# Summing the squares of the residual on TensorE, tile by tile in PSUM, in a fused two-block transformer kernel

## The edit

The squares of each residual tile go straight to TensorE: after the products of tile k, `sum_squares` multiplies each block of the squares by a column of ones and adds it in PSUM onto the sums of the tiles before. GpSimd's additions and its `accp` go; a buffer of squares is free once TensorE has read it, and the eighth group itself signals that the sums are there. The rest is the same.

```diff
--- before.py
+++ after.py
@@ -84,6 +84,7 @@
 
 SQ = {name: KD * n for n, name in enumerate(("post1", "post1f", "ln", "post2", "post2f"))}
 SQP = {name: KD * n for n, name in enumerate(("pre1", "pre1f", "pre2", "pre2f"))}
+SQPU = {name: (KD - 1) * n for n, name in enumerate(SQP)}
 
 NORMS = {"pre1": (L1 // 6, 6), "post1": (N1 // 6, 6), "pre1f": (N1 // 6, 6), "post1f": (P, QB), "pre2": (P, QB),
          "ln": (P, QB), "post2": (P, QB), "pre2f": (P, QB), "post2f": (P, QB)}
@@ -147,7 +148,6 @@
         ident = put("ident", [P, P])
         sq = put("sq", [P, 2, L1])
         acc = put("acc", [P, L1])
-        accp = put("accp", [P, L1])
         rstd = put("rstd", [P, L1])
         tmp = put("tmp", [P, 2, L1])
         stage = put("stage", [P, 2, 544])
@@ -355,17 +355,6 @@
             pool.wait_ge(set_up, 9)
             pool.tensor_copy(ident_r[:, :], ident[:, :]).then_inc(set_up, 1)
 
-            def add_squares_of_res(name, width):
-
-                for k in range(KD):
-                    pool.wait_ge(sqp_ready, SQP[name] + k + 1)
-                    if k == 0:
-                        pool.tensor_copy(accp[:, 0:width], sq[:, 0, 0:width]).then_inc(sqp_used, 1)
-                    else:
-                        pool.wait_ge(sqp_used, SQP[name] + k)
-                        pool.tensor_tensor(accp[:, 0:width], accp[:, 0:width], sq[:, k % 2, 0:width], ALU.add) \
-                            .then_inc(sqp_used, 1)
-
             def taps_of(m):
 
                 row, product, src = work[:, m % 2 + 2, 0:SEQ], tmp[:, 1, 0:SEQ], cin2[:, m, :]
@@ -381,8 +370,6 @@
                     pool.wait_ge(pool_products, t + (TAPS - 1) * (m - V_CONV))
                     pool.tensor_tensor(row, row, product, ALU.add).then_inc(pool_taps, 1)
 
-            add_squares_of_res("pre1", L1)
-
             pool.wait_ge(bias_copied, NG)
             for g in range(NG):
                 pool.dma_start(bias_dram[g * HEADS:(g + 1) * HEADS, :],
@@ -397,12 +384,9 @@
                 pool.dma_start(bias_copies[n], bass.AP(bias_dram.tensor, n * BIAS_W, [[0, P], [1, BIAS_W]])) \
                     .then_inc(bias_spread, 16)
             pool.wait_ge(bias_spread, 16 * NG * HEADS)
-            add_squares_of_res("pre1f", N1)
-            add_squares_of_res("pre2", SEQ)
             pool.wait_ge(glu_done, 1)
             for m in range(V_CONV, KD):
                 taps_of(m)
-            add_squares_of_res("pre2f", SEQ)
 
             pool.wait_ge(rstd_ready, 6)
             for k in range(1, KD, 2):
@@ -454,8 +438,8 @@
                             last.then_inc(w_used, 1)
                     if k >= lag:
                         last = three_passes(1, 1, k - lag, k - lag, operand, spans, k == lag, k == KD + lag - 1)
-                    if norm is not None and k == KD + 0:
-                        sum_channels(norm, accp)
+                    if norm is not None and k < KD:
+                        sum_squares(norm, k)
                     if norm is not None and k == KD + 1:
                         spread_inverse(norm)
                 last.then_inc(w_used, 1)
@@ -488,14 +472,20 @@
             def sum_channels(name, src):
 
                 w, blocks = NORMS[name]
-                if src is accp:
-                    pe.wait_ge(sqp_used, SQP[name] + KD)
-                else:
-                    pe.wait_ge(sq_used, 2 + SQ[name] + KD)
+                pe.wait_ge(sq_used, 2 + SQ[name] + KD)
                 for b in range(blocks):
                     last = pe.matmul(ps[0:w, SUMS, b:b + 1], src[:, b * w:(b + 1) * w], ones[:, 0:1],
                                      start=True, stop=True)
                 last.then_inc(sums_ready, 1)
+
+            def sum_squares(name, k):
+
+                w, blocks = NORMS[name]
+                pe.wait_ge(sqp_ready, SQP[name] + k + 1)
+                for b in range(blocks):
+                    last = pe.matmul(ps[0:w, SUMS, b:b + 1], sq[:, k % 2, b * w:(b + 1) * w], ones[:, 0:1],
+                                     start=(k == 0 and b == 0), stop=(k == KD - 1), skip_group_check=True)
+                last.then_inc(sums_ready if k == KD - 1 else sqp_used, 1)
 
             def spread_inverse(name):
 
@@ -728,7 +718,7 @@
                     if landed is not None and k < 2:
                         w_to_hi(0, k)
                     if k >= 2:
-                        act.wait_ge(sqp_used, SQP[name] + k - 1)
+                        act.wait_ge(sqp_used, SQPU[name] + k - 1)
                     act.activation(sq[:, k % 2, 0:b - a], res[:, k, a:b], ACT.Square).then_inc(sqp_ready, 1)
                 act.preload_act_table(ACT.Sqrt)
                 piece_used(phase, 0)
```

## The program it belongs to

```python
def rmsnorm(x, g):
    var = jnp.mean(x * x, axis=-1, keepdims=True)
    return x * lax.rsqrt(var + RMS_EPS) * g

h   = rmsnorm(h_res, g_mix_pre);   proj = h @ w_in          # "pre1"
h_res = h_res + rmsnorm(mix_out, g_mix_post)
h2  = rmsnorm(h_res, g_ffn_pre);   up = conv(h2 @ w_up)     # "pre1f"
...
x   = x + rmsnorm(ffn_out, g_ffn_post)
h   = rms_norm(x, norm_mix_pre);   proj = h @ w_in_2        # "pre2"
...
h   = rms_norm(x, norm_ffn_pre);   u = h @ w_up_2           # "pre2f"
```

## Where the time went without the edit

| | |
|---|---|
| time, median of 3 | 1793.09 us (1789.38 to 1793.33) |
| span of the profiled execution | 1789.0 us |
| busy: TensorE products | 1665.6 us (93%) |
| busy: VectorE | 1186.0 us (66%) |
| busy: ScalarE | 557.9 us (31%) |
| busy: GpSimd | 245.7 us (14%) |
| GpSimd's squares: copies (L363), additions (L366) | 4, median 1122 ns; 28, median 1594 ns |
| TensorE's waits for VectorE's low part (L1031) in the stretch of pre1, pre1f, pre2, pre2f | 0.9, 8.5, 7.7, 7.7 us |
| product of `accp` and ones (L496) | 40 instructions, 2 for each block |

### Its profile

The page is one execution under the profiler, slowest core; times in us unless marked ns, Lnnn a source line. Parts: engine busy times, 40 slices in busy tenths (PEclk is TensorE's granted clock), DMA queues, the critical chain, the costliest instruction groups (busy, mean ns, idle before and its releaser), DMA issues.

```text
span 1789.0 us, 26042 instructions
## 1 busy us (share of the span) xinstructions
PE 1665.6 (93%) x9386; PEld 1444.1 (81%) x9386; DVE 1186.0 (66%) x1490; ACT 557.9 (31%) x719; POOL 245.7 (14%) x191
## 2 busy tenths in 40 slices
PE   7999999799999999799767799999999899999996
PEld 6999999699999888587546678888777688888885
DVE  5334464688888522656999998845563888888324
ACT  4223233422222222422112233456533422222221
POOL 3010000200000000202888800000000200000001
PEclk9999999799999999799888899999999799999998
DMA  4342212122222233122111112222222122222332
GB/s 145 121 149 94 82 61 92 47 88 89 94 94 92 96 106 106 47 94 97 59 47 47 62 61 96 86 71 71 87 89 94 50 97 97 95 95 94 99 103 80
DMA packets 44844, 155.40 MB, mean 87 GB/s; under 512 B 5338, under 2 KB 5850, under 8 KB 44800
## 3 DMA queue, kind: packets, MB, share of 16 engines
q1 hardware_dynamic: 41760, 147.26, 24.8%
q0 software_dynamic: 1312, 4.91, 0.9%
q10 hardware_dynamic: 1728, 2.62, 0.5%
HBM read 152.65 MB, written 6.06 MB: 89 GB/s over the span
## 4 chain that ended last, share of the span: by engine, by line
PE 81%; DVE 16%; ACT 2%; issue 1%; DMA 0%; DVEq 0%; SPq 0%; ACTq 0%
PE ps L421 76%; DVE work L1340 8%; DVE wlo L1003 2%; DVE res L1060 1%; PE ps L648 1%; DVE xl L1031 1%; PE ps L629 1%; PE ps L507 1%; DVE tmp L1055 1%; PE ps L591 1%; ACT whi L692 1%; PE ps L636 0%; DVE probs L1355 0%; DVE probs L1369 0%; DVE small L1360 0%
## 5 line engine op out<-in xcount | busy, mean ns | idle before, releaser
L421 PE MATMUL ps<-xh,whi 128*128 128x258 f32 (+2 forms) x2048 | 593.6, 338 | 72.1 <-DVE wlo L1003 44.3
L421 PE MATMUL ps<-xl,whi 128*128 128x258 f32 (+2 forms) x2048 | 584.1, 334 | 0.0
L421 PE MATMUL ps<-xh,wlo 128*128 128x258 f32 (+2 forms) x2048 | 583.1, 333 | 0.0
L1003 DVE TENSOR_TENSOR wlo<-raw,whi 128x1024 fp32r<-128x1024 f32 x270 | 347.1, 1286 | 235.4 <-ACT whi L692 235.0
L692 ACT ACTIVATE whi<-raw 128x1024 fp32r<-128x1024 f32 x272 | 288.0, 1059 | 661.2 <-PE ps L421 660.2
L421 PEld LDWEIGHTS ps<-xh,whi 128*128 128x128 f32 x2048 | 353.0, 193 | 122.3 <-DVE wlo L1003 48.9
L421 PEld LDWEIGHTS ps<-xh,wlo 128*128 128x128 f32 x2048 | 352.4, 193 | 37.4
L421 PEld LDWEIGHTS ps<-xl,whi 128*128 128x128 f32 x2048 | 353.1, 193 | 36.4 <-issue 1.0
L1340 DVE SCALAR_TENSOR_TENSOR work<-cin,vecs,work 128x512 f32<-128x512 f32 x180 | 204.4, 1135 | 5.2
L421 PE MATMUL ps<-fl,whi 128*128 128x512 f32 x352 | 137.0, 389 | 0.0
L421 PE MATMUL ps<-fh,whi 128*128 128x512 f32 x352 | 137.0, 389 | 0.0
(11 more groups left out here) (184 smaller groups left out, 1734.1 us busy)
## 6 DMA issues: line engine op xcount, KB each, us to landing
raw<-w_dram SPq DMA_DIRECT2D x272, 512.0 KB, 3.3
bias_copies_dram<-bias_rows_dram POOLq DMA_DIRECT2D x12, 320.0 KB, 4.0
res<-x_dram SPq DMA_DIRECT2D x8, 264.0 KB, 7.2
bias<-bias_copies_dram ACTq DMA_DIRECT2D x8, 256.0 KB, 2.9
out_dram<-res SPq DMA_DIRECT2D x8, 256.0 KB, 2.0
dftp<-dftp_dram POOLq DMA_DIRECT2D x1, 550.7 KB, 5.0
bias<-bias_copies_dram ACTq DMA_DIRECT2D x4, 128.0 KB, 2.1
vecs<-vec_dram SPq DMA_DIRECT2D x1, 364.0 KB, 7.8
```

The source lines that it names most:

```text
L421: last = pe.matmul(ps[:, 2 * pair + h, 0:b - a], w[:, slot, cols], xx[:, k, a:b], start=start and n == 0, stop=stop and n == 2)
L1003: dve.tensor_tensor(wlo[:, slot, :], raw[:, slot, :], whi[:, slot, :].bitcast(F32), ALU.subtract).then_inc(w_split, 1)
```

## Measured

The edit cost 2.0% of the run time.

The changed kernel took 1824.99 us (median; 1824.02 to 1832.41) against 1792.49 us: ratio 1.0196, 95% interval 1.0174 to 1.0218. It is slower, by 32.5 us. The profiled execution took 1825.27 us with a span of 1823.1 us.

What follows compares the result with a forecast made beforehand. In the four norm stretches TensorE was taken as the bound, with waits for VectorE's low part between. The terms 32 - 14 - 10 - 1 gave +7 us, so 1800 us, between 1789 and 1812.

Steps and rivals of the forecast that it cites:

- added TensorE time: Four norms: 28 more groups of one-column products cost TensorE 24 us at full clock, some 8 us more at 0.50: 32 us.
- gaps filled: TensorE's waits for VectorE between the first two tiles' products: groups fill 4 to 5 us in three stretches, about 1 in the first.
- operands and clock that come sooner: Four norms: with GpSimd silent operands come sooner, and denser TensorE may reach the full clock sooner: perhaps 10 us saved.
- the spreading: Before the spreading in the norms: the wait for the inverse root goes, saving 1 us.
- the direction: Whole kernel: slower, by +7 us in sum; chance 0.53 of being slower by over 0.3%.
- the price of one group: Square sums on TensorE: 0.81 us for four blocks at full clock, about 0.9 us for six, about twice that at 0.50.
- step one: First two tiles of each norm: TensorE, packed more densely, may reach the full clock sooner; within the perhaps 10 us saved.
- its worse side: Later groups of the norms: one-column products may not lift the clock, which stays at 0.50: 1810 us; no chance given.
- step two: VectorE's product takes 0.74 us without GpSimd's addition, 1.77 us beside it, so operands come some 4 us sooner per norm.

## Review

### Why the prediction was wrong

The prediction was 1800 us (1789 to 1812), slower by 7 us: added TensorE time 32 us, less 14 us of gaps filled, less 10 us for operands and clock that come sooner, less 1 us at the spreading. The kernel took 1825.0 us, slower by 32.5 us.

**The main cause.** The groups of one-column products, put between the tiles, hold TensorE's clock at its low level. With the 28 added groups left out the kernel took 1780.0 us, so they cost 45 us, 1.6 us each. With wide products of about the same length in the same places (1.70 us at the low clock against 1.56 us, 0.93 us at the full one against 0.81 us) it took 1792.5 us: 12.5 us more than without groups, which is their work less the waits they fill and the earlier clock. The difference, 32.5 us, is as large as the whole loss; the rest nearly cancels, these 12.5 us against the 9.7 us by which the kernel without groups is faster than the kernel before beside it (1789.7 us), the moved tensors already in it. In the fourth norm the wide ones had the granted clock at 0.99 from 4 us after the start on; with the one-column ones it stayed at 0.50 for 24 us, in which TensorE was busy without a pause. The traces give the same size another way: the 28 groups added 42.1 us on TensorE, where at the full clock (0.81 to 0.89 us each) they are 23.7 us, and the three-pass products of the four stretches took 66.6 us, waits left out, against 55.0 us in the kernel without groups. That is 30 us.

What it is about these products stays open. They have one moving column and are plain float32; the wide ones had 258 to 512 columns and were fp32r, and no run changes one of the two alone.

**Right: the direction, the price of one group, and the gaps.** Four blocks take 0.81 us at the full clock before and after. A group of six blocks took 0.87 to 0.89 us where 0.9 was put, and the low level about doubles both. TensorE's waits for VectorE's low part went from 24.8 to 10.8 us, the 14 us foreseen.

**Wrong step one: the full clock comes sooner because TensorE is packed more densely.** It came later. The prediction counted two or three groups per norm at the low clock; 23 of the 32 ran there (5, 5, 7 and 6), and so did 8, 8, 12 and 10 of each norm's 16 three-pass products of the first two tiles, 1 to 4 more per norm than before. Term by term, over the four stretches:

| term | predicted, us | in the traces, us |
|---|---|---|
| groups on TensorE | +32 | +42.1 |
| waits between the tiles | -14 | -14.3 |
| operands and clock sooner: three-pass products | -10 | +0.4 |
| spreading | -1 | -0.4 |
| sum, four norms | +7 | +27.9 |

The +0.4 us is two things that cancel: nine more of the three-pass products at the low clock, 0.6 us each, and short gaps that the record of waits doesn't hold. With the 6.7 us of the down projections (below) and 0.5 us less elsewhere the profiled span grew by 34.1 us. The fourth norm shows it in full, from its first product to the end of its spreading: 1391.06 to 1413.85 before, 1415.98 to 1444.90 after, 6.1 us more:

| fourth norm | us |
|---|---|
| groups: 6 x 1.56 + 1.14 + 0.81 = 11.3, where one of 0.8 stood | +10.5 |
| three-pass products at the low clock: 10 in place of 8, 0.6 each | +1.2 |
| gaps between the tiles, start to start | -5.2 |
| wait before the spreading, and the spreading | -0.4 |

(The record of waits has 4.1 us for those gaps: a product's modelled end reaches beyond its start-to-start share.) The prediction named this case, clock low through the later groups, as its worse side and put it at 1810 us. It is worth more, and not by the late rise alone: eight groups of the fourth norm put together behind all tiles took 8.7 us and pulled the granted clock from 1.00 down to the low level while they ran, and that kernel took 1824.6 us, as much as with the groups spread out. So the clock is lost with the groups between the tiles and with the groups behind them.

The Trainium skill says on its page "TensorE: Matmul & The Clock Gate", section "What's actually happening", that the default is the throttled state and that activity releases it. That agrees with the wide products in the groups' places (0.50, then 0.99). With the groups, TensorE was recorded busy for 24.00 of 24.00 us and stayed at 0.50, so the record of busy time isn't enough to tell that the clock will rise.

**Wrong step two: the operands that come sooner.** They would have. VectorE's low part took 0.75 us throughout and not up to 1.77 us, and with the groups left out the operands of the fourth norm came every 2.0 us and the whole kernel took 1780.0 us, 9.7 us less than the 1789.7 us of the kernel before beside it, in spite of the slower down projections. In the changed kernel TensorE took about 3.0 us for a tile and its group at the low clock, 4.3 us from the fifth tile on, so VectorE waited in its place (up to 3.51 us for ScalarE, which waited for TensorE's release of the squares). VectorE got faster, but in the changed kernel TensorE was the bound of these stretches.

The Trainium skill's page "SBUF — State Buffer", section "Terms", states a rule that fits VectorE's two durations: VectorE and GpSimd share a port pair that one of them holds for a whole instruction while the other is blocked. The rows agree: 1.77 us beside a GpSimd addition, 0.75 us with none.

**Missing: the place of the tensors.** With `accp` gone every later tensor moved by 2112 bytes, and the products of the two down projections went from 389 to 394 ns, some 0.44 us for each output tile, 6.7 us in all. With 64 unused bytes in its place they took 389 ns again and the kernel 6.4 us less (1818.6 us). Nothing in the prediction asked what the removal of a buffer moves.

### What to carry to other kernels

A reduction by one-column products of float32 is short in the trace, but on a TensorE that bounds the kernel it was paid twice here: with its own time, and with the clock of the wide products around it. Price such groups at the low clock (here 1.56 us against 0.81 us for four blocks of float32) unless they are few and stand alone between long runs of wide products, as the single group per norm did before. When an engine off the path is relieved, ask whether the freed time can still reach the path; and when a buffer is removed, look at the durations of unchanged instructions on the tensors that moved.

### What the hardware showed beyond that

- The clock can stay low, and fall, while TensorE is recorded busy: with one-column products between the tiles the granted clock was 0.50 over 24 us of unbroken work; with eight groups in a row it was 1.00 for the first 4 us and had a mean of 0.64 in the next 4.6 us, and in another norm it was 0.50 for the last 6.6 us of such a row.
- A product of 512 columns in fp32r took 389 or 394 ns by the place of its moving operand, 64 bytes apart; for x2h it was 398, 393 and 394 ns at three places. Which property of the address decides isn't settled.
- The first norm, which had only 0.9 us of waits, gained nearly as much as the others when GpSimd was silent and the groups were left out: its stretch became 4.6 us shorter, the other three 4.7, 5.0 and 4.9 us. Most of its gain was the clock: 2 of its three-pass products ran at the low level in place of 7, at some 0.6 us each.
